# Prompt attention: values on column halves of TensorE, two heads' scores issued together

### Which function is being tuned?

```python
def attend_shared(q, k, v, mask):
    s = jnp.einsum('bthgd,bkhd->bthgk', q, k, preferred_element_type=jnp.float32) * HEAD_DIM ** -0.5
    p = masked_softmax(s, mask)
    return jnp.einsum('bthgk,bkhd->bthgd', p.astype(v.dtype), v), p
...
    o = g[..., 0:1] * o_cmp + g[..., 1:2] * o_slc + g[..., 2:3] * o_win
```

### What was edited?

The order of the pairs becomes tile, branch, heads, so that four successive pairs hold the 8 heads of one branch and tile. The scores wait for both heads' masks and are then issued for the two heads in turn, in one piece, a pair ahead of the transposes. V becomes the stationary operand, 64 columns for each head, the first head on the lower and the second on the upper half of the array's columns, and the transposed probabilities move; the output comes out with its elements on the partitions. After 8 heads ScalarE copies it to SBUF, TensorE transposes it back, VectorE scales it by gate over sum, and GpSimd adds it to the output; GpSimd forms the ratios for 8 heads at once. Each bank of the transpose tile gets a semaphore of its own: up to four chunks, one head uses one bank (ScalarE copies the first head, VectorE the second); above, a head's chunks are split in halves over both banks. The buffers of the transposed probabilities are doubled by reusing two tiles of the compressed branch, and the rows of zeros share memory with the end of the output, so they are stored earlier. The diff, cut to its core:

```diff
--- before.py
+++ after.py
...
         Sm = [[sb(f"probs{a}{gr}", [P, SEQ]) for gr in range(2)] for a in range(2)]
-        PT = [sb(f"probsT{u}", [P, NT, P]) for u in range(2)]
+        Pc, PcT = sb("cmp_probs", [P, NT, P]), sb("cmp_probsT", [P, NT, P])
+        PT = [[sb(f"probsT{gr}", [P, NT, P]) for gr in range(2)], [Pc, PcT]]
...
-        nm, L, r = sb("neg_max", [P, 4]), sb("row_sum", [P, 4]), sb("gate_over_sum", [P, 4])
-        minus_one, inv = sb("minus_one", [P, 1]), sb("inv_sum", [P, 4])
-        Pc, PcT = sb("cmp_probs", [P, NT, P]), sb("cmp_probsT", [P, NT, P])
+        OT, scaled = ([sb(f"{n}{u}", [P, 512]) for u in range(2)] for n in ("outT", "scaled_out"))
+        nm, L, r = sb("neg_max", [P, 4]), sb("row_sum", [P, 2, 8]), sb("gate_over_sum", [P, 2, 8])
+        minus_one, inv = sb("minus_one", [P, 8]), sb("inv_sum", [P, 2, 8])
...
-        zeros = sb("zero_rows", [P, D])
+        zeros = y[:, NT - 2:NT].rearrange("p a b -> p (a b)")
...
-        pairs = [(t, c, br) for t in range(NT) for c in range(4) for br in range(2)]
+        pairs = [(t, br, c) for t in range(NT) for br in range(2) for c in range(4)]
         NP_ = len(pairs)
-
...
+        NG_ = NP_ // 4
...
+        unit = {}
+        through = {}
+        count = [0, 0]
+        for s in range(NP_):
+            n = chunks(s)
+            for gr in range(2):
+                parts = ((0, 0, (n + 1) // 2), (1, (n + 1) // 2, n)) if n > 4 else ((gr, 0, n),)
+                for bank, low, high in parts:
+                    count[bank] += 1
+                    unit[s, gr, bank] = (low, high, count[bank])
+                through[s, gr] = tuple(count)
...
+            def ratio(n):
+                t, br, u = n // 2, n % 2, n % 2
+                for gr in range(2):
+                    g.wait_ge(exped[gr], 4 * n + 4)
+                nc.gpsimd.tensor_tensor(inv[:, u], L[:, u], minus_one[:], ALU.pow)
                 g.drain()
-                if s >= 2:
-                    g.wait_ge(added[gr], s - 1)
-                nc.gpsimd.tensor_tensor(r[:, at:at + 1], k.gd[:, t, col:col + 1], inv[:, at:at + 1], ALU.mult)
-                g.drain().then_inc(ratioed[gr], 1)
-
-            for s in range(NP_):
-                for gr in range(2):
-                    ratio(s, gr)
+                if n >= 2:
+                    g.wait_ge(o_scaled, n - 1)
+                nc.gpsimd.tensor_tensor(r[:, u], k.gd[:, t, 8 * br + 8:8 * br + 16], inv[:, u], ALU.mult)
+                g.drain().then_inc(ratioed, 1)
+
+            def add(n):
+                t = n // 2
+                if n == 0:
+                    g.wait_ge(y_start, NT)
+                g.wait_ge(o_scaled, n + 1)
+                nc.gpsimd.tensor_tensor(y[:, t], y[:, t], scaled[n % 2][:], ALU.add)
+                g.drain().then_inc(added, 1)
+
+            for n in range(NG_ + 1):
+                if n < NG_:
+                    ratio(n)
+                if n:
+                    add(n - 1)
...
-            def scores(s, low, high):
-                t, c, br = pairs[s]
-                k0, n = first_key(t, br), keys(t, br)
-                for i in range(low, min(n, high), 512):
+            def scores(s):
+                t, br, c = pairs[s]
+                k0, n = first_chunk(s) * P, chunks(s) * P
+                if s:
+                    for gr in range(2):
+                        pe.wait_ge(masked[gr], s)
+                for i in range(0, n, 512):
                     w = min(512, n - i)
                     for gr in range(2):
-                        if i == 0 and s:
-                            pe.wait_ge(masked[gr], s)
                         rows = slice(gr * 64, gr * 64 + 64)
                         mm = nc.tensor.matmul(pS[gr][:, i // 512, 0:w], k.qrT[rows, c, t * P:(t + 1) * P],
                                               K[br][rows, k0 + i:k0 + i + w], start=True, stop=True)
@@ -1184,31 +1206,39 @@
                             mm.then_inc(scored[gr], 1)

             def turn(s, gr):
-                n = keys(pairs[s][0], pairs[s][2])
                 pe.wait_ge(exped[gr], s + 1)
-                before = s if gr else s - 1
-                if before >= 0:
-                    pe.wait_ge(copied_a[1 - gr], before + 1)
-                    if wide_until(before):
-                        pe.wait_ge(copied_b[1 - gr], wide_until(before))
-                for i in range(n // P):
-                    mm = nc.tensor.transpose(pT[:, i // 4, (i % 4) * P:(i % 4 + 1) * P], Sm[s % 2][gr][:, i * P:(i + 1) * P],
-                                             k.ident[:])
-                mm.then_inc(turned_[gr], 1)
-
-            def values(s, gr):
-                if s == 0 and gr == 0:
+                for bank in range(2):
+                    if (s, gr, bank) in unit:
+                        low, high, n = unit[s, gr, bank]
+                        if n > 1:
+                            pe.wait_ge(copied[bank], n - 1)
+                        for i in range(low, high):
+                            mm = nc.tensor.transpose(pT[:, bank, (i - low) * P:(i - low + 1) * P],
+                                                     Sm[s % 2][gr][:, i * P:(i + 1) * P], k.ident[:])
+                        mm.then_inc(turned_[bank], 1)
+
+            def values(s):
+                t, br, c = pairs[s]
+                k0, n, out = first_chunk(s), chunks(s), pO[s // 4 % 2]
+                if s == 0:
                     pe.wait_ge(v_loaded, 32)
-                t, c, br = pairs[s]
-                k0, n = first_key(t, br) // P, keys(t, br) // P
-                pe.wait_ge(copied_a[gr], s + 1)
-                if n > 4:
-                    pe.wait_ge(copied_b[gr], wide_until(s))
-                if s >= 1:
-                    pe.wait_ge(added[gr], s)
+                if s >= 8 and s % 4 == 0:
+                    pe.wait_ge(o_scaled, s // 4 - 1)
+                for bank in range(2):
+                    if through[s, 1][bank]:
+                        pe.wait_ge(copied[bank], through[s, 1][bank])
                 for i in range(n):
-                    mm = nc.tensor.matmul(pO[gr][:, 0:P], PT[gr][:, i], V[br][:, k0 + i], start=(i == 0), stop=(i == n - 1))
-                mm.then_inc(valued[gr], 1)
+                    for gr in range(2):
+                        mm = nc.tensor.matmul(out[gr * 64:gr * 64 + 64, c * P:(c + 1) * P], V[br][:, k0 + i, gr * 64:gr * 64 + 64],
+                                              PT[s % 2][gr][:, i], start=(i == 0), stop=(i == n - 1))
+                        if i == n - 1:
+                            mm.then_inc(valued[gr], 1)
+
+            def turn_back(n):
+                pe.wait_ge(ot_ready, n + 1)
+                for c in range(4):
+                    mm = nc.tensor.transpose(pO[n % 2][:, c * P:(c + 1) * P], OT[n % 2][:, c * P:(c + 1) * P], k.ident[:])
+                mm.then_inc(o_turned, 1)

...
-            for s in range(NP_ + 2):
+            scores(0)
+            for s in range(NP_ + 1):
+                if s + 1 < NP_:
+                    scores(s + 1)
                 if s < NP_:
-                    scores(s, 0, 512)
-                if 1 <= s <= NP_:
-                    turn(s - 1, 0)
-                if s >= 2:
-                    values(s - 2, 1)
+                    turn(s, 0)
+                if s >= 5 and s % 4 == 1:
+                    turn_back(s // 4 - 1)
+                if s:
+                    values(s - 1)
                 if s < NP_:
-                    scores(s, 512, SEQ)
-                if 1 <= s <= NP_:
-                    turn(s - 1, 1)
-                    values(s - 1, 0)
+                    turn(s, 1)
+            turn_back(NG_ - 1)
...
             def mask_and_max(s, gr):
-                t, c, br = pairs[s]
-                n = keys(t, br)
+                br, n = pairs[s][1], chunks(s) * P
                 at = (s % 2) * 2 + gr
                 mask = mask_win[:, 0:WK] if br and n == WK else mask_sel[:, SEQ - n:SEQ]
                 v.wait_ge(scored[gr], s + 1)
                 if s >= 2:
-                    v.wait_ge(turned_[gr], s - 1)
+                    for bank in range(2):
+                        if through[s - 2, gr][bank]:
+                            v.wait_ge(turned_[bank], through[s - 2, gr][bank])
                 nc.vector.tensor_tensor_reduce(Sm[s % 2][gr][:, 0:n], pS[gr][:].rearrange("p a b -> p (a b)")[:, 0:n], mask,
                                                1.0, -NEG, ALU.add, ALU.min, nm[:, at:at + 1])
                 v.drain().then_inc(masked[gr], 1)

-            def copy_high(s, gr):
-                n = keys(pairs[s][0], pairs[s][2])
-                if n > 512:
-                    v.wait_ge(turned_[gr], s + 1)
-                    if s >= 1:
-                        v.wait_ge(valued[gr], s)
-                    nc.vector.tensor_copy(PT[gr][:, 4:n // P].rearrange("p a b -> p (a b)"), pT[:, 1, 0:n - 512]
-                                          ).then_inc(copied_b[gr], 1)
-
```

(184 more changed lines are left out.)

### What does the profiler show before the change?

One profiled execution on the slowest core, in us unless ns is written; L12 is line 12 of the kernel. 1 busy time (PEld: TensorE's weight loads), 2 busy tenths in 40 slices (PEclk: granted clock), 3 DMA queues, 4 the chain that ended last, 5 costly groups with the idle time before them and its releaser, 6 DMA issues. The chain is left out here.

```text
span 2465.5 us, 37659 instructions
## 1 busy us (share of the span) xinstructions
PE 2242.3 (91%) x11523; PEld 1645.9 (67%) x11523; DVE 796.9 (32%) x2239; ACT 461.2 (19%) x1053; POOL 397.5 (16%) x631
## 2 busy tenths in 40 slices
PE   7999998979999699999878998969999999999990
PEld 4675755859999466777654544547777777777760
DVE  3334342650000344445333677611111111111115
ACT  1111111420000155444120100001111111111111
POOL 0000000122321043222000000012222222222212
PEclk9999996968999689999898999989999999999995
DMA  6111102348885700000504210069999999999984
GB/s 245 49 34 49 34 25 99 97 126 276 286 283 177 183 10 10 5 6 5 209 1 157 86 45 18 36 257 359 340 364 355 347 363 350 358 352 348 359 257 163
DMA packets 183742, 439.12 MB, mean 178 GB/s; under 512 B 49836, under 2 KB 119413, under 8 KB 157209
## 3 DMA queue, kind: packets, MB, share of 16 engines
q1 hardware_dynamic: 129968, 327.48, 36.0%
q0 software_dynamic: 26016, 85.16, 13.4%
q10 hardware_dynamic: 27648, 25.18, 3.2%
HBM read 383.02 MB, written 69.78 MB: 184 GB/s over the span
## 5 line engine op out<-in xcount | busy, mean ns | idle before, releaser
L2498 PE MATMUL e_pG<-e_gate,e_xT 128*128 128x256 f32 x1072 | 244.9, 382 | 1.1 <-ACT e_xT L2538 1.1
L2498 PE MATMUL e_pG<-e_up,e_xT 128*128 128x256 f32 x1072 | 242.3, 379 | 0.0
L2512 PE MATMUL e_pY<-e_down,e_hT 128*128 128x512 f32 x536 | 241.2, 593 | 0.5 <-ACT e_hT L2555 0.5
L966 PE MATMUL ph<-pages,weight_room 128*128 128x128 f32 x2048 | 232.7, 277 | 0.0
L966 PEld LDWEIGHTS ph<-pages,weight_room 128*128 128x128 f32 x2048 | 231.1, 194 | 0.7 <-issue 0.2
L2498 PEld LDWEIGHTS e_pG<-e_up,e_xT 128*128 128x128 f32 x1072 | 204.1, 190 | 27.3
L2498 PEld LDWEIGHTS e_pG<-e_gate,e_xT 128*128 128x128 f32 x1072 | 200.9, 192 | 26.1 <-ACT e_xT L2538 1.6
L2452 POOL DMA_INDIRECT s_acc<-e_y,add_rows x67 | 106.3, 1587 | 573.0 <-ACT e_y L2572 567.5
L2584 DVE TENSOR_TENSOR e_h<-e_silu,e_pG 128x256 f32<-128x256 f32 x67 | 28.2, 421 | 436.1 <-ACT e_silu L2551 436.1
L2512 PEld LDWEIGHTS e_pY<-e_down,e_hT 128*128 128x128 f32 x536 | 97.0, 191 | 96.7 <-issue 96.7
L1210 PE MATMUL att_pO<-v_rows,probsT 128*128 128x128 f32 x1056 | 143.6, 281 | 0.0
(11 more groups left out here) (501 smaller groups left out, 2840.2 us busy)
## 6 DMA issues: line engine op xcount, KB each, us to landing
e_gate<-i_exp_gate SPq DMA_DIRECT2D x67, 1024.0 KB, 6.6
e_up<-i_exp_up SPq DMA_DIRECT2D x67, 1024.0 KB, 8.7
e_down<-i_exp_down SPq DMA_DIRECT2D x67, 1024.0 KB, 7.7
pages<-i_cache_kv_cmp ACTq DMA_DIRECT2D x192, 128.0 KB, 6.4
pages<-i_cache_kv_cmp SPq DMA_DIRECT2D x192, 128.0 KB, 5.8
pages<-i_cache_kv_cmp POOLq DMA_DIRECT2D x128, 128.0 KB, 5.8
w_in_sb<-i_w_in SPq DMA_DIRECT2D x3, 2048.0 KB, 15.9
weight_room<-i_x SPq DMA_DIRECT2D x8, 512.0 KB
```

Source lines behind the costliest of these rows:

```text
L966: mm = nc.tensor.matmul(ph[h][:, kv * P:kv * P + n], w1[:, kv, c], moving(c, kv), start=(c == 0), stop=(c == EC - 1))
L2498: mm = nc.tensor.matmul(pG[u][:, at:at + FE], xT[u][:, c], w[u][:, c], start=(c == 0), stop=(c == DC - 1))
L2512: mm = nc.tensor.matmul(pY[u][:, h], hT[u][:, f], wd[u][:, f, h * 512:(h + 1) * 512], start=(f == 0), stop=(f == 1))
```

### What were the times without the change?

| | |
|---|---|
| time, median of 3 runs | 2474.47 us (2467.34 to 2474.48) |
| span of the profiled execution | 2465.5 us |
| busy in the span: TensorE matmuls / weight loads | 2242.3 us (91%) / 1645.9 us (67%) |
| VectorE / ScalarE / GpSimd | 796.9 us (32%) / 461.2 us (19%) / 397.5 us (16%) |
| TensorE, values of the prompt's attention (1,056 records) | 143.6 us |
| TensorE, transposes of the probabilities (528 records) | 87.5 us |

### What did the forecast say?

TensorE was taken to bound the prompt's attention: its last stretch falls from 56 to 42 us, a quarter, which over 327 us is 82 us less, with some 2 us for the tail: about 2390 us from 2474, range 2365 to 2430.

### Did it help?

The kernel now needs 3.3% less time.

The kernel takes 2388.28 us (median of 4, 2383.78 to 2390.57) against 2470.9 us (median of 4 runs beside it): ratio 0.9671, interval 0.9652 to 0.9691, so 82.6 us less. The profiled execution has a span of 2388.9 us.

The account below looks back on a forecast made before the run.

Parts of the forecast that it names:

- The main cause: Prompt attention: two heads' values run at once on column halves, 0.24 us a chunk instead of 2 x 0.24.
- A step that was off: Last 56 us of the prompt's attention: TensorE shows work for 55.09 us at full clock, so it bounds the stretch.
- the saving on scores: Prompt attention: both heads' scores always start together, 0.28 us a chunk; more when the second waits for its mask.
- the terms for a chunk of both heads: TensorE in the last stretch of attention: scores 0.28, transposes 0.27, values 0.24 us, over 52 chunks 41 us.
- The last tile of queries: Last stretch of attention: 41 us of chunks plus two turnings back of about 0.6 us, 42 instead of 56 us.
- The tail behind the last values: End of the prompt's attention: some 2 us longer after the change.
- the ratio of the last stretch: Whole 327 us of attention: the last stretch's saving carried over, 0.25 x 327 = 82 us less.
- The strongest risk that the prediction named: Attention: granted clock stays at 0.62 as at 867 to 892 us, kernel about 2540 us; slower had chance 0.04.
- The prediction's reason, more pauses: Attention: more TensorE pauses would keep the granted clock at 0.62, so 42 us of work become 68.

### Why was the prediction right, and where its steps were not?

The prediction was about 2390 us, 82 us less, because TensorE, said to bound the prompt's attention, does the values of two heads at once and always starts their scores together. It took 2388.28 us, 82.6 us less. The main cause held: the two heads' values run side by side on the column halves. That the number was met so closely is luck in part, since some 30 us of the gain are waits that its terms hardly priced (below).

**The main cause, shown.** With V stationary on the two column halves, the values of both heads cost what one head's cost: 32 records in 1.97 us against 16 in 1.95 us. When the two heads' values were parted by transposes and all else was left as changed, the kernel took 2443.51 us, 55 of the 82.6 us back. In the last four tiles, at full clock, the sum closes: their 184 chunks of 128 keys at 0.245 us are 45 us, less the 4.5 us for which TensorE paused there in the changed kernel, against 40.4 us measured. The Trainium skill's page TensorEngine Tiling (Array Packing), section Performance Considerations, advises this swap of the stationary and the moving operand for a moving side of at most 64 columns, with two column tiles; the trace agrees with its factor of 2.

**It is the halves side by side, not the columns saved.** The kernel before moved 128 columns of V and used 64. Moving only 64 there took the values of eight chunks from 1.95 to 1.90 us, and the kernel became slower, 2482.28 us. The last four tiles of queries, at full clock, came out 2.0 us faster; the loss lies in two tiles that ran at the lower clock, 79.9 us against 60.7. What holds the pace with 64 columns is open. Each record has its own load of 128x128 weights, of 0.19 us, and these loads overlap: 16 records in 1.90 us are one in 0.12 us. Whether the load or a fixed cost of each record sets that was not tried. With 128 columns the columns themselves may do so: in the scores 512 columns take about 0.5 us a record (four in 1.98 us), an estimate of 0.124 us for 128.

**A step that was off: TensorE's busy time was not all work.** The prediction took 55.09 us busy in the last 56 us as the work of TensorE. When the kernel before was made to wait for both heads' masks ahead of the scores, its time stayed (ratio 1.0010, interval 1.0000 to 1.0020), yet TensorE was busy for 284.58 of 331.2 us instead of 321.36 of 325.6. The first head's scores had run alone, on half of the array's rows, inside the wait for the second head's mask: four records of scores that stood as 2.34 us became 1.24 us of waiting and 1.13 us of work. So the saving of the loop, 84.2 us, has two parts, estimated with this run's 284.6 us as the work before. Work: from 284.6 to 231.4 us, 53 us, which is 264 chunks of 128 keys, all that the stage has, at 0.24 us for the values (63 us) less 16 turnings back at 0.66 us (10.6 us; each transposes the output of eight heads back). Waits: from 41 (325.6 less 284.6) to 10 us (241.4 less 231.4), 31 us. The Trainium skill's page Perfetto Trace Analysis, section Identifying the Most-Contended Engine, says that the busy share of matmuls is not a good measure of how close TensorE is to roofline; these runs agree, with 99% and 86% busy in loops of 325.6 and 331.2 us.

**What took the waits away.** The prediction put the saving on scores down to two heads that start together. That alone, in the kernel before, gave nothing. In the changed kernel the second set of buffers is needed for it: with one set of buffers for the transposed probabilities instead of two, TensorE's work stayed near (238.0 us) and its pauses went from 10 to 48.6 us, and the kernel took 2432.22 us. Starting together is still needed: with the second head's scores put behind the transposes the kernel took 2483.31 us. There 1,024 keys cost 1.98 us for each head and not for both, 66 us for the whole stage at full clock, and the second and the third tile of queries ran longer at the lower clock. How much of the 31 us the doubled buffers give and how much the scores that are issued a pair ahead was not tried apart.

**The sum.** Of the terms for a chunk of both heads, 0.28, 0.27 and 0.24 us, the scores came out at 0.25 (1.99 us for eight), the transposes at 0.27 and the values at 0.246. The last tile of queries was forecast at 42 us, from 56, and took 43.6 us to its last values, of them 40.68 us busy. The tail behind the last values was put at 2 us longer and is 3.1 us longer. The 82 us for the stage came from carrying the ratio of the last stretch, a quarter, over to all of it, and the stage gained 81.1 us. That this fits is luck in part: the values less the turnings back, over all 264 chunks, give 53 us. The ratio held in the small tiles too, for another reason: the first four tiles of queries went from 123.0 to 90.3 us (from their first exponentials), where the values less the turnings back are worth 14 us at full clock (80 chunks at 0.24 us less eight at 0.66); the rest there are waits and clock.

**The strongest risk that the prediction named** was a clock that stays low, with 2540 us. It did not come: in the second tile of 128 queries 0.85 was granted, 0.86 before. But it was a real risk: with 64 moving columns in the kernel before, and with the second head's scores behind the transposes in the changed one, the second tile ran wholly at 0.50, the lower level of 1.2 GHz, and the third at 0.50 and 0.77; in the latter case these two tiles cost 74.2 us instead of 45.3. The prediction's reason, more pauses, is not what the runs show: in the latter case TensorE showed no pause in these tiles (74.2 us busy of 74.2), while with one set of buffers, and 48.6 us of pauses in the loop, they were granted 0.82 and 1.00.

### What carries over to other kernels?

A product whose moving operand is only half of the array wide can be turned round: the narrow operand becomes stationary on one column half, a second independent product takes the other half, and the two, issued chunk by chunk in turn, cost the time of one (here 1.97 against 1.95 us for eight chunks); the output comes out transposed, and turning it back only once for eight heads (0.66 us) keeps that cheap. Look behind a busy share near 100%: work that an engine does inside a wait counts as busy, and making it wait for everything first showed the wait here at no cost (ratio 1.0010). When an engine's work shrinks by a fifth, its buffers and the order of issue must loosen with it, or the waits take half of the gain back: 44 of 82.6 us here, when the copies had one set of buffers instead of two.

### What did the runs show that was not expected?

- Matmuls on the two column halves ran side by side though the program had one head's chunks behind the other's: around the change of heads the second head's first records started before the first head's last ones, and parting the two heads by other work cost twice as much (55 us) as putting one head's chunks behind the other's (26 us).
- The granted clock stayed at 0.50 through stretches in which TensorE showed 100% busy: 45.27 of 45.27 us with the 64 moving columns, 38.25 of 38.25 us with the second head's scores behind the transposes. The changed kernel had 1.00 and 0.85 in the same tiles (the third and the second). With the 64 columns, busy may hide waits for a mask, as in the kernel before. What made the difference is open; no run isolated it.
- Half as many moving columns saved almost nothing: 64 for each load of 128x128 weights cost 1.90 us for 16 records, 128 columns 1.95 us. What sets the pace there, the loads or another cost of each record, no run parts.
